# Gate/up weights in 4 MB transfers over pairs of ring slots

### What is the reference?

```python
# x (1, 256, 1024) f32; D = 1024, 32 experts, top-4, d_ff = 1024
h = concat(pad, meta, x)
xn = rms_norm(h); proj = xn @ w_in                    # 1024 x 2816
attn = swa_sink_attention(q_a, k_a, v_a)              # 8 heads, window of 2 chunks
ret = group_norm(retention(q_r, k_r, v_r)) * silu(g_r)
h = h + concat(rms(attn), ret) @ w_out
xf = rms_norm(h)
top_vals, top_idx = top_k(xf @ router_w + router_b, 4)
combine = scatter(softmax(top_vals))
for e in range(32):
    gu = xf @ w_gate_up[e] + b_gate_up[e]             # 1024 x 2048, 8 MB
    gate, up = minimum(gu[:, :1024], 7), clip(gu[:, 1024:], -7, 7)
    y = ((up + 1) * gate * sigmoid(1.702 * gate)) @ w_down[e] + b_down[e]   # 1024 x 1024, 4 MB
    moe += combine[:, e:e+1] * y
return (h + moe)[:, 64:]
```

### Which lines change?

The gate/up matrices of an expert are loaded as two transfers of 4 MB, each with 32 KB per partition, into two neighbouring slots; down matrices stay at 2 MB. To keep a contiguous 32 KB per partition, four consecutive feature rows (instead of two) go to one partition, and the order of features follows in `feat` and the small table. A 4 MB transfer waits until both of its slots are free and raises the semaphore of the first one. The order of the slots changes so that pairs are neighbours (`RING_ORDER`), and in the body slots are reused in units of two by the list `BODY_UNIT`. Some gate/up transfers stay halves of 2 MB (16 KB per partition): chunks 0, 1 and 6 to 9 of the first group, and chunks 12 to 15 of the last. In the first group chunk 2 (with 3) is issued before chunk 1.

```diff
@@ -47,6 +47,7 @@
 SLOT = 2048
 EARLY = 12
 SINGLES = 20
+ROWS = 4
 BIG = 2 * SLOT
 NSLOT = SINGLES // 2
 GU, DOWN = 4, 2
@@ -64,7 +65,7 @@
 IN_CHUNKS = [(g, k, SLOT // p[2]) for g, p in enumerate(PROJ) for k in range(0, KT, SLOT // p[2])]
 GROUP_END = [sum(1 for c in IN_CHUNKS if c[0] <= g) for g in range(len(PROJ))]
 PRE = len(IN_CHUNKS) + 4
-RING_ORDER = (2, 3, 4, 6, 7, 8, 9, 5, 0, 1)
+RING_ORDER = (2, 3, 6, 7, 4, 5, 8, 9, 0, 1)
 
 
 TAB = {}
@@ -105,46 +106,71 @@
     return ring_slot(HEAD + j)
 
 
+BODY_UNIT = (0, 1, 2, 3, 0, 1, 4, 2, 0, 1, 3, 4)
+
+
 def body_slot(j):
 
-    if j % 8 in (2, 3, 6, 7):
-        j = j % 8
-    elif j >= NSLOT + 2:
-        j = j - 12
-    return ring_slot(HEAD + BODY + j)
+    return ring_slot(HEAD + BODY + 2 * BODY_UNIT[j // 2] + j % 2)
 
 
 def body_before(j):
 
     same = [m - BODY * w for w in (0, 1) for m in range(BODY) if body_slot(m) == body_slot(j) and m - BODY * w < j]
-    return max(*same, j - NSLOT)
-
-
-HEAD_FILLS = [sum(1 for i in range(HEAD) if ring_slot(i) == s) for s in range(NSLOT)]
-EARLY_FILLS = [sum(1 for j in range(BODY) if early_slot(j) == s) for s in range(NSLOT)]
-BODY_FILLS = [sum(1 for j in range(BODY) if body_slot(j) == s) for s in range(NSLOT)]
-END_FILLS = [sum(1 for j in range(BODY) if body_slot(j) == s and j not in HOLE) for s in range(NSLOT)]
+    first = BODY_UNIT.index(BODY_UNIT[j // 2]) == j // 2
+    return max(*same, 2 * BODY_UNIT[j // 2] + j % 2 - NSLOT if first else -BODY)
+
+
+EARLY_HALVES, END_HALVES = (0, 6, 8), (12, 14)
+EARLY_ORDER = (0, 2, 1, *range(4, BODY))
+
+
+def whole(j, halves=()):
+
+    return j % EC < GU and j - j % 2 not in halves
+
+
+def filled(slot_of, j, halves):
+
+    return slot_of(j - j % 2 if whole(j, halves) else j)
+
+
+def fills(slot_of, n, halves=(), hole=()):
+
+    return [sum(1 for j in range(n) if j not in hole and filled(slot_of, j, halves) == s
+                and not (whole(j, halves) and j % 2)) for s in range(NSLOT)]
+
+
+def place(slot_of, j, halves=()):
+
+    s = filled(slot_of, j, halves)
+    return s, sum(1 for m in range(j + 1) if filled(slot_of, m, halves) == s and not (whole(m, halves) and m % 2))
+
+
+HEAD_FILLS = fills(ring_slot, HEAD)
+EARLY_FILLS = fills(early_slot, BODY, EARLY_HALVES)
+BODY_FILLS = fills(body_slot, BODY)
+END_FILLS = fills(body_slot, BODY, END_HALVES, HOLE)
 ROUND_FILLS = [HEAD_FILLS[s] + EARLY_FILLS[s] + (GROUPS - 2) * BODY_FILLS[s] + END_FILLS[s] for s in range(NSLOT)]
 
 
 def head_full(i, r):
 
-    s = ring_slot(i)
-    return 16 + r * (16 * ROUND_FILLS[s])
+    s, n = place(ring_slot, i)
+    return s, 16 * n + r * (16 * ROUND_FILLS[s])
 
 
 def early_full(j, r):
 
-    s = early_slot(j)
-    earlier = sum(1 for m in range(j) if early_slot(m) == s)
-    return 16 * (HEAD_FILLS[s] + earlier + 1) + r * (16 * ROUND_FILLS[s])
-
-
-def body_full(j, g, r):
-
-    s = body_slot(j)
-    before = HEAD_FILLS[s] + EARLY_FILLS[s] - BODY_FILLS[s] + sum(1 for m in range(j) if body_slot(m) == s)
-    return g * (16 * BODY_FILLS[s]) + r * (16 * ROUND_FILLS[s]) + 16 * (before + 1)
+    s, n = place(early_slot, j, EARLY_HALVES)
+    return s, 16 * (HEAD_FILLS[s] + n) + r * (16 * ROUND_FILLS[s])
+
+
+def body_full(j, g, r, end=False):
+
+    s, n = place(body_slot, j, END_HALVES if end else ())
+    before = HEAD_FILLS[s] + EARLY_FILLS[s] - BODY_FILLS[s] + n
+    return s, g * (16 * BODY_FILLS[s]) + r * (16 * ROUND_FILLS[s]) + 16 * before
 
 
 def mixer_table():
@@ -175,7 +201,7 @@
         return np.broadcast_to(a.reshape(1, -1), (P, a.size))
 
     def pairs(a):
-        return a.reshape(KT // 2, P, 2, -1).transpose(1, 0, 2, 3).reshape(P, -1)
+        return a.reshape(KT // ROWS, P, ROWS, -1).transpose(1, 0, 2, 3).reshape(P, -1)
 
     f = np.float32
     t = dict(
@@ -376,7 +402,7 @@
 
         def feat(k):
 
-            return slice(2 * P * (k // 2) + k % 2, 2 * P * (k // 2 + 1), 2)
+            return slice(ROWS * P * (k // ROWS) + k % ROWS, ROWS * P * (k // ROWS + 1), ROWS)
 
         def tok(t):
 
@@ -426,11 +452,16 @@
                 sp.dma_start(slot(pre_slot(c)).rearrange("p (i n) -> p i n", i=2),
                              w_out[j]).then_inc(slot_full[pre_slot(c)], 16)
 
-            gu = a["w_gate_up"][0].rearrange("e (k p i) n -> e k p (i n)", p=P, i=2)
+            gu = a["w_gate_up"][0].rearrange("e (k p i) n -> e k p (i n)", p=P, i=ROWS)
             dn = a["w_down"][0].rearrange("e (j p i) n -> e j p (i n)", p=P, i=4)
 
             def load_gate_up(e, k, d):
-                sp.dma_start(big(d), gu[bass.ds(e, 1), k].rearrange("e p n -> (e p) n")).then_inc(big_full[d], 16)
+                sp.dma_start(ring[:, d * BIG:(d + 2) * BIG], gu[bass.ds(e, 1), k].rearrange("e p n -> (e p) n")).then_inc(big_full[d], 16)
+
+            def load_half(e, c, d):
+
+                rows = gu[bass.ds(e, 1), c // 2].rearrange("e p n -> (e p) n")
+                sp.dma_start(big(d), rows[:, (c % 2) * BIG:(c % 2 + 1) * BIG]).then_inc(big_full[d], 16)
 
             def load_rows(e, c, d, parts):
 
@@ -454,29 +485,38 @@
 
             def load_head(r):
 
-                for i in range(HEAD):
+                for i in range(0, HEAD, 2):
                     if not isinstance(r, int):
                         if i == 0:
                             sp.wait_ge(chunk_used, r * PER_ROUND + PRE)
                     else:
                         wait_mixer(ring_slot(i))
-                    load_gate_up(0, i, ring_slot(i))
+                        wait_mixer(ring_slot(i + 1))
+                    load_gate_up(0, i // 2, ring_slot(i))
 
             def load_body(g, r, head=False, end=False):
 
-                for j in range(BODY):
+                halves = EARLY_HALVES if head else END_HALVES if end else ()
+                for j in EARLY_ORDER if head else range(BODY):
                     if end and j in HOLE:
                         continue
                     u, c = divmod(j, EC)
+                    if whole(j, halves) and j % 2:
+                        continue
+                    last = j + 1 if whole(j, halves) else j
                     s = early_slot(j) if head else body_slot(j)
                     if not head:
-                        sp.wait_ge(chunk_used, g * BODY + r * PER_ROUND + (PRE + HEAD + body_before(j) + 1))
+                        sp.wait_ge(chunk_used, g * BODY + r * PER_ROUND + (PRE + HEAD + body_before(last) + 1))
                     elif HEAD + j >= NSLOT:
-                        sp.wait_ge(chunk_used, r * PER_ROUND + (PRE + HEAD + j - NSLOT + 1))
+                        sp.wait_ge(chunk_used, r * PER_ROUND + (PRE + HEAD + last - NSLOT + 1))
                     elif isinstance(r, int):
                         wait_mixer(s)
-                    if c < GU:
-                        load_gate_up(g * UNROLL + (u + 1), c, s)
+                        if last > j:
+                            wait_mixer(s + 1)
+                    if whole(j, halves):
+                        load_gate_up(g * UNROLL + (u + 1), c // 2, s)
+                    elif c < GU:
+                        load_half(g * UNROLL + (u + 1), c, s)
                     elif end and (g * UNROLL + u, c - GU) in row_part:
                         load_rows(g * UNROLL + u, c - GU, s, row_part[g * UNROLL + u, c - GU])
                     else:
@@ -1513,11 +1553,10 @@
                     ins.then_inc(chunk_used, 1)
 
             def wait_chunk(q, g, r):
-                if isinstance(g, int) and g == 0:
-                    pe.wait_ge(big_full[early_slot(q)], early_full(q, r))
-                    return big(early_slot(q))
-                pe.wait_ge(big_full[body_slot(q)], body_full(q, g, r))
-                return big(body_slot(q))
+                early = isinstance(g, int) and g == 0
+                s, n = early_full(q, r) if early else body_full(q, g, r, isinstance(g, int))
+                pe.wait_ge(big_full[s], n)
+                return big(early_slot(q) if early else body_slot(q))
 
             def wait_down(c, g, r, u):
                 return wait_chunk(u * EC + GU + c, g, r)
@@ -1593,7 +1632,8 @@
                 for k in range(KT):
                     pe.wait_ge(head_sb, r * KT + (k + 1))
                     if k % 2 == 0:
-                        pe.wait_ge(big_full[ring_slot(k // 2)], head_full(k // 2, r))
+                        s, n = head_full(k // 2, r)
+                        pe.wait_ge(big_full[s], n)
                     gate_up(k, big(ring_slot(k // 2)), xg_of(0, 0, k))
                     if k % 2 == 0 and k < KT - 2:
                         pe.wait_ge(head_sb, r * KT + (k + 2))
```

### Where does the old version spend its time?

One profiled execution on the slowest core, in us unless ns is written; L12 is line 12 of the kernel. 1 busy time (PEld: TensorE's weight loads), 2 busy tenths in 40 slices (PEclk: granted clock), 3 DMA queues, 4 the chain that ended last, 5 costly groups with the idle time before them and its releaser, 6 DMA issues.

```text
span 1068.3 us, 12363 instructions
## 1 busy us (share of the span) xinstructions
PE 1012.9 (95%) x4893; PEld 418.3 (39%) x4893; DVE 281.6 (26%) x629; ACT 109.3 (10%) x224; POOL 31.8 (3%) x31
## 2 busy tenths in 40 slices
PE   9999999999999999999999999999999999999997
PEld 5765464333333333333333333333333333323332
DVE  2442443222222222222222212221222222122212
ACT  2032131000000000000000000000000000000001
POOL 0700000000000000000000000000000000000000
PEclk9999999999999999999999999999999999999999
DMA  9954679999999999999999999999999999999996
GB/s 310 353 219 158 264 294 391 430 427 422 428 427 428 428 428 428 429 428 429 428 428 429 428 429 429 428 429 428 429 428 428 429 428 428 429 428 428 428 423 247
DMA packets 38857, 425.47 MB, mean 398 GB/s; under 512 B 3984, under 2 KB 5008, under 8 KB 14416
## 3 DMA queue, kind: packets, MB, share of 16 engines
q1 hardware_dynamic: 37600, 424.07, 95.1%
q10 hardware_dynamic: 1232, 1.05, 0.3%
HBM read 424.06 MB, written 1.05 MB: 398 GB/s over the span
## 4 chain that ended last, share of the span: by engine, by line
PE 55%; DMA 42%; SPq 2%; issue 0%; DVE 0%; ACT 0%; DVEq 0%
DMA ring<-in_w_down 40%; PE bank L1490 22%; PE bank L1509 11%; PE bank L1457 4%; PE bank L1470 3%; PE bank L1115 3%; PE bank L1342 3%; PE bank L1153 2%; DMA ring<-in_w_in 2%; PE bank L1426 1%; PE bank L1502 1%; SPq L414 1%; PE bank L1171 1%; PE bank L1161 0%; PE bank L1475 0%
## 5 line engine op out<-in xcount | busy, mean ns | idle before, releaser
L1490 PE MATMUL bank<-ring,xT 128*64 128x512 f32 x2048 | 452.9, 594 | 0.8 <-DVE xT L938 0.6
L1509 PE MATMUL bank<-ring,xT 128*64 128x512 f32 x992 | 223.5, 596 | 46.3 <-DMA ring<-in_w_down 46.2
L1490 PEld LDWEIGHTS bank<-ring,xT 128*64 128x64 f32 x2048 | 142.3, 137 | 268.0 <-issue 250.6
L1027 DVE TENSOR_TENSOR h<-h,bank 128x512 f32<-128x512 f32 x128 | 82.0, 684 | 261.1 <-PE bank L1470 261.1
L1509 PEld LDWEIGHTS bank<-ring,xT 128*64 128x64 f32 x992 | 67.8, 137 | 199.5 <-issue 118.7
L981 DVE TENSOR_TENSOR xT<-bank,table 128x512 f32<-128x512 f32 x30 | 20.8, 692 | 217.6 <-PE bank L1457 217.6
L1470 PE MATMUL bank<-area 64*128 64x512 f32 x256 | 72.0, 640 | 0.9 <-ACT area L681 0.9
L1013 DVE TENSOR_SCALAR area<-bank 128x512 f32<-128x512 f32 x32 | 22.1, 692 | 190.8 <-PE bank L1490 190.8
L1457 PEld LDWEIGHTS bank<-area,xr 128*128 128x128 f32 x480 | 58.8, 196 | 24.3 <-issue 24.3
L1457 PE MATMUL bank<-area,xr 128*128 128x128 f32 x480 | 64.5, 288 | 0.0
L1115 PE MATMUL bank<-ring,xT 128*128 128x512 f32 (+1 forms) x128 | 53.1, 555 | 0.5 <-DMA ring<-in_w_in 0.5
(11 more groups left out here) (191 smaller groups left out, 409.6 us busy)
## 6 DMA issues: line engine op xcount, KB each, us to landing
ring<-in_w_gate_up SPq DMA_DIRECT2D x128, 2048.0 KB, 34.5
ring<-in_w_down SPq DMA_DIRECT2D x61, 2048.0 KB, 33.7
ring<-in_w_in SPq DMA_DIRECT2D x10, 1024.0 KB, 15.4
ring<-in_w_down SPq DMA_DIRECT2D x12, 512.0 KB, 14.8
ring<-in_w_out SPq DMA_DIRECT2D x4, 1024.0 KB, 14.9
ring<-in_mixer_table SPq DMA_DIRECT2D x1, 1136.0 KB, 18.3
xT<-in_xT SPq DMA_DIRECT2D x4, 272.0 KB, 4.1
ring<-in_w_in ACTq DMA_DIRECT2D x4, 256.0 KB, 7.1
```

What stands on the lines that cost most here:

```text
L1027: V.tensor_tensor(o, o, bank[b[j]][:], ALU.add).then_inc(add_sb, 1)
L1490: ins = T.matmul(bank[f][CAP * j:CAP * (j + 1), :], lhs, src[:, c0:c0 + 512], start=False, stop=(k == KT - 1))
L1509: ins = T.matmul(o[CAP * j:CAP * (j + 1), :], left[:, i, CAP * c:CAP * (c + 1)], src[:, i * D + j * 512:i * D + (j + 1) * 512], start=(c = ...
```

### How fast was the old version?

| | |
|---|---|
| time, median of 3 | 1070.01 us |
| profiled execution, its own time | 1070.38 us |
| its span | 1068.3 us |
| TensorE busy | 1012.9 us, 95% |
| DMA, mean over the span | 398 GB/s |
| bytes read from HBM | 424.06 MB |
| TensorE idle on down weights (L1509) | 46.2 us |
| gate/up and down transfers, median from issue to landing | 34.5 and 33.7 us |

### What happened to the run time?

Run time went up by 0.89%.

The kernel after takes 1079.72 us (median of 4 runs, 1079.56 to 1081.6) against 1069.85 us before: a ratio of 1.0089, 95% interval 1.0077 to 1.0101. It is slower by about 9.5 us by the ratio (9.9 us between the medians). The profiled execution has a span of 1077.5 us (1068.3 before).

The account below looks back on a forecast made before the run. The weights' stream was taken as the bound from about 190 us on. 1070.0 - 4.7 (longer rows) + 2.7 (coarser waits) = 1068.0, put at 1067.5 us for a likely smaller gap, range 1063.0 to 1072.0.

Parts of the forecast that it names:

- TensorE's time for an expert: Expert loop: TensorE could take an expert in 26.55 us but gets one every 29.37 us; no term in the sum.
- Longer rows: Gate/up loads: 32 KB rows instead of 16 KB save 0.16 us an expert, over 29 experts -4.7 us.
- Coarser waits: First refills: four single transfers become two pairs issued later, leaving a stream gap never won back, +2.7 us.
- The gap around 190 us: Stream idle from about 190.7 us, earlier transfers through, to 193.4 us, when a new one begins: 2.7 us.
- A second loss that was said to cost nothing: After the first refills: waits for pairs and later slot reuse cost nothing, as TensorE gains 2.8 us lead an expert.
- Both together: Whole kernel: -4.7 us for row length and +2.7 us for waits, from 1070.0 to 1068.0 us.
- The way to the other side: Strongest case for slower: 32 KB rows run no faster and pairs open two gaps, 1075.4 us; chance of slower 0.13.

### Why was the prediction wrong?

The prediction said 1067.5 us, within 1063.0 to 1072.0; the kernel takes 1079.72 us against 1069.85 (1070.36 in a later set of 19 runs). The main cause of the slowdown is that the gather matmuls now read their stationary operand in steps of four floats, 16 bytes, instead of two. To give each partition 32 contiguous KB of weights, four consecutive features share a partition, so `feat` picks every fourth feature of `xr`. The weight loads of these 128x128 matmuls went from 196 to 328 ns, 16 of them with their matmuls from 2.08 to 3.93 us, and an expert on TensorE from 26.55 to 28.40 us. The old kernel with this step alone, every transfer unchanged, took 1078.67 us against 1070.36; the new kernel without it 1069.51 us.

- **The step that failed: TensorE's time for an expert, taken as unchanged.** The prediction read 26.55 us an expert for TensorE from the trace of before, called the weights' stream the bound from 190 us on, and left TensorE out of the sum. It named the removed rows and the added waits, but not that `feat`, in the same diff, also sets the address step of an operand that TensorE reads 480 times in the expert loop. The term left out is 1.85 us for each of 30 experts, 55.6 us of TensorE time by the profile, and 4.7 us more in 40 gather matmuls outside these.
- **Why 55.6 us of work became about 9.5 us of time.** Before, TensorE had 26.55 us of work to 29.37 us of stream, but it stood idle only after it had used up the weights that lay ready: its first wait for weights came at about 487 us, and all these waits together were 46.4 us. The gather's growth filled these first, and the rest showed: in the spans, 52.9 us more busy time and 43.7 us less idle time are 9.2 us. Now TensorE waits for no weights until about 900 us, and 2.7 us in all. The stream shows the same: TensorE freed slots later, so between 180 and 300 us the stream moved 383 instead of 425 GB/s, 11.8 us of bytes, of which 430 against 428 GB/s later won 3.5 us back. That the stream would bound the kernel from 190 us on was thus true only as long as TensorE freed the slots in time, and there it had nothing to spare.
- **Longer rows, -4.7 us: right in size.** With 32 KB per partition the new kernel without the slow gather took 1069.51 us, and with the same bytes at the same places in 16 KB rows 1073.77 us: 4.3 us. The stream moved 431 against 428 GB/s from 400 to 1000 us. The prediction had taken a fixed 10 to 11 ns a row from rows of 16, 4 and 2 KB; its size fits at 32 KB. The runs show that 4 MB transfers are worth 4.3 us in all; they do not part the longer row from the smaller number of transfers, so the cost per row is not shown to be the cause. The Trainium skill's page "DMA: Bandwidth & Descriptors", section "Why small descriptors are slow (HBM only)", names a fixed overhead per packet; the trace agrees in kind, with 428 and 431 GB/s at two row lengths.
- **Coarser waits, +2.7 us: nearly right, by luck in part.** The new kernel with the fast gather and each pair issued as two transfers of 2 MB took 3.4 us more than before. The gap around 190 us was forecast at 2.7 us and is worth 1.9 us there, 1.0 us with transfers of 4 MB. A second loss that was said to cost nothing, 420 instead of 426 GB/s between 200 and 300 us, is worth 1.4 us in both.
- **Both together.** They were forecast at 2.0 us of gain; with transfers of 4 MB and the fast gather it was 0.9 us, within the noise. A third term was missing: in that kernel TensorE's clock fell in the last expert that waits for the stream, and 32 matmuls took 10.10 instead of 7.04 us on the path to the end.
- **What became of the gain.** In the change as made it is not measured: no run has the slow gather with transfers of 2 MB in pairs. From 600 to 900 us, at 430 GB/s, every step of the chain of waits is TensorE's. But TensorE's 2.7 us of waits at the end say that the stream is hardly ahead there, so slower rows could well have cost time.
- **The way to the other side** was given as rows that run no faster and two gaps, 1075.4 us. The rows did run faster, and the gap by pairs was worth 1.0 us; the large gap of the change came from TensorE. A rival in which TensorE grows until it is the bound was not among those considered.

The Trainium skill's page "SBUF — State Buffer", section "Door 1: The DMA port swizzle (why `[64,N]` ≈ `[32,N]`)", says that SBUF has lines of 16 bytes and that at least two accesses should fall in one line for full speed. Steps of one, two and four floats put four, two and one element in such a line, and the runs show 191, 196 and 328 ns for a weight load of the gather: the trace agrees with "at least two" there. The same passage also calls steps up to four floats free; here a step of four costs 67% on the gather's weight load, and the measurement decides. That lines are the mechanism is not shown by these runs: no step of three or eight floats was tried, and the weight loads in the transposes of `h` took as long with steps of four floats as with two (210 and 209 ns).

### What carries over to other kernels?

A layout that makes transfers longer also spreads the partner operand: follow every slice that the new layout changes to the engine that reads it, and price it by its row. Before taking a bound as fixed, compare what the other engine can spare with its possible growth: TensorE had 29.37 - 26.55 = 2.8 us an expert to spare, but only after 487 us, and a small group of matmuls grew by 1.85 us an expert from the first expert on. In matmuls like this gather, keep the step of a float32 stationary operand at two elements or less if you can, or store the operand in the order in which it will be read.

### What did the runs show of the hardware?

- A 128x128 float32 weight load of the gather took 191, 196 and 328 ns at steps of one, two and four floats. Not every weight load with such a step becomes slow. The transposes of `h` use the same `feat`, and `h` is their stationary operand too (transposes of a piece of 16 columns load 128x16). Their weight loads took 209 ns with steps of two before and 210 ns with four after, and their matmuls 292 and 293 ns; transposes of neighbouring floats of `xr` loaded in 140 ns. What sets the two apart is open.
- With the 4 MB transfers the waits of TensorE are fewer and longer, and behind most of the long ones its clock falls. Before, two waits of 1.13 and 1.25 us an expert left the granted clock at 1.00. In the new kernel with the gather in steps of two, 12 waits lasted 1.85 to 2.38 us. Behind 8 of them 32 matmuls took 8.7 to 10.1 us instead of about 7.1; behind the other 4, of 1.85 and 1.86 us, they took the usual 7.09. One of the eight (timeline of TensorE; the wait and its releaser are in brackets), and windows behind the wait:

```profile
617.03 8.78 PE L1534 MATMUL bank<-ring,xT 128*64 128x512 f32 x32 [1.85 <-DMA ring<-in_w_gate_up]
```

```profile
617.00:621.00 4.00, 3.97 (x12) 1.23 (x14) 0.00 (x0) 0.00 (x0) 0.00 (x0) 0.63 1.07 459
621.00:625.70 4.70, 4.70 (x22) 1.39 (x18) 0.00 (x0) 0.00 (x0) 0.00 (x0) 0.95 0.91 390
625.70:635.00 9.30, 9.30 (x46) 3.57 (x46) 1.30 (x3) 0.96 (x2) 0.00 (x0) 1.00 1.01 430
```

The granted clock was 0.63 over the first 4 us, between the two levels of 1.2 and 2.4 GHz (0.5 and 1.0), 0.95 over the next 4.7 us and then full. Seven of the eight lie where TensorE goes on to wait for the stream, and the rate of the stream there, 431 GB/s, did not suffer. The eighth is the last wait for a transfer, and its 3.1 us lie on the path to the end. What decides whether the clock falls is not shown.
